# A hybrid encoder layer: the first groups by pass, and two gate blocks moved from attention into a twelfth seven-product pair

### Which function is being tuned?

```python
def _layer(x, ...):                       # 1024 prompt rows, then the same for 32 sample rows
    z = x @ w["w_in"]                     # (1024) -> 6416 columns
    gq, gk, gv, gr, ga, sq, sk, sv, mq, gl = jnp.split(z, SPLIT_AT, axis=-1)
    log_a = jax.nn.log_sigmoid(ga @ w["w_gla_a2"] + w["b_gla_a"]) / GLA_TAU
    o_a, gla_s = gla_chunked(gq * GLA_DK ** -0.5, gk, gv, log_a, gla_s0, 64)   # 4 heads of 128
    y_a = (rms_norm(o_a, w["gla_norm_g"]) * jax.nn.silu(gr)) @ w["w_br_gla"]
    y_b = swa(partial_rope(sq), partial_rope(sk), sv, w["swa_sinks"]) @ w["w_br_swa"]  # window 128
    y_c = mem_attention(mq, mem_k, mem_v) @ w["w_br_mem"]                      # 256 memory tokens
    g_a, g_b, g_c = jnp.split(jax.nn.sigmoid(gl + w["b_gate"]), 3, axis=-1)
    x = layer_norm(ALPHA * x + (g_a * y_a + g_b * y_b + g_c * y_c) @ w["w_o"], ...)
    f, conv_new = conv_ffn(x, conv_hist, w["w_up"], w["conv_w"], w["conv_b"], w["w_down"])
    return layer_norm(ALPHA * x + f, ...), ...
```

### What was edited?

The first two groups of the first dense block are computed pass by pass (eight matmuls of hi by hi, then hi by lo, then lo by hi), and tiles of x are turned between them in another order; fewer filler matmuls stand ahead of them. The return of z before GLA comes in three transfers instead of two. NZ goes from 11 to 12: two gate blocks that were fill in attention become a twelfth pair, attention keeps 18 slices instead of 24, and each of its steps gets six of a slice's eight parts (`ATT_UNITS`). Attention's middle steps are unrolled.

```diff
-NZ = 11
+NZ = 12
+Z_LAST = (NZ - 1) % 2
-Z_GATES = (12, 14, 6, 8)
+Z_GATES = (12, 14, 6, 8, 22)
+ATT_UNITS = 6
...
+    def att_units(i, j):
+        first = (6 * i + j - 3) * ATT_UNITS
+        return [divmod(u, KD) for u in range(first, first + ATT_UNITS)]
+    def att_fill(i, j):
+        ends = [s for s, k in att_units(i, j) if k == KD - 1 and s >= 0]
+        return ends[0] if ends else None
...
         sp.wait_ge(q.z_back, 16)
-        z_again(2 * P, TT)
+        z_again(2 * P, 4 * P)
...
                 if f < NFILL:
                     fill_load(f)
+                    if f == 2:
+                        z_again(4 * P, TT)
...
-        last = gate_loop(T_GATE_B // 2, 16, 4, gate_st2, PS_GATE_B)
+        last = gate_loop(T_GATE_B // 2, 16, 3, gate_st2, PS_GATE_B)
...
+        def slice_by_pass(s, t, beside):
+            c, w = GROUPS[s]
+            for n_, (a, x) in enumerate(((w_hi, act_hi), (w_hi, act_lo), (w_lo, act_hi))):
+                if n_ == 0:
+                    pe.wait_ge(q.w_split_hi, 1)
+                    pe.wait_ge(q.x_hi_done, x_hi_count(t))
+                if n_ == 1:
+                    pe.wait_ge(q.x_lo_done, x_lo_count(t))
+                if n_ == 2:
+                    tile_start(0, 0)
+                for k in range(KD):
+                    last = pe.matmul(bank(s)[:, 0:w], a[0][:, k, :], x[:, k, c:c + w], start=n_ == 0 and k == 0,
+                                     stop=n_ == 2 and k == KD - 1, skip_group_check=True)
+                    if (n_, k) in beside:
+                        x_turn(beside[n_, k])
+            last.then_inc(q.proj_done, 1)
+        zeros(8)
         pe.wait_ge(q.consts, 16)
-        for t in range(3):
-            x_turn(t)
-        for _ in range(24):
+        x_turn(0)
+        x_turn(1)
+        zeros(6)
+        x_turn(2)
+        for _ in range(16):
             pe.transpose(bank(0)[:, 0:P], ident[:, :], ident[:, :])
-        tile_start(0, 0)
-        pe.wait_ge(q.x_lo_done, x_lo_count(2))
-        proj_slice(0, 0, 0, 0, {0: lambda: x_turn(3), 2: lambda: x_turn(4), 4: lambda: x_turn(5)})
-        pe.wait_ge(q.x_lo_done, x_lo_count(5))
-        proj_slice(1, 1, 0, 1, {1: lambda: x_turn(6), 3: lambda: x_turn(7), 5: lambda: x_turn(8)})
+        slice_by_pass(0, 2, {(0, 3): 3, (1, 3): 4, (2, 3): 5})
+        slice_by_pass(1, 5, {(0, 3): 6, (1, 1): 7, (2, 1): 8})
...
         def gate_slice_b(i, j, beside=None):
-            if j % 3 == 0:
-                tile_start(i + (T_GATE_B // 2 + j // 3 - 1), 1 - j // 3)
-            proj_slice(i * 6 + (PS_GATE_B + j - 3), (PS_GATE_B + j - 3) % 2, 1 - j // 3, j % 3, beside)
+            for n_, (s, k) in enumerate(att_units(i, j)):
+                slot, (c, w) = s // 3 % 2, GROUPS[s % 3]
+                out = bank((PS_GATE_B + s) % 2)[:, 0:w]
+                if k == 0:
+                    if s % 3 == 0:
+                        tile_start((T_GATE_B + s // 3) // 2, slot)
+                    pe.wait_ge(q.proj_free, PS_GATE_B + s - 1)
+                last = product(out, w_hi[slot][:, k, :], w_lo[slot][:, k, :], act_hi[:, k, c:c + w], act_lo[:, k, c:c + w],
+                               k == 0, k == KD - 1)
+                if k == KD - 1:
+                    last.then_inc(q.proj_done, 1)
...
         x_out(0, act_hi)
         x_out(1, act_hi)
+        x_out(0, xf)
         x_out(2, act_hi)
         split_hi(0, 0)
-        x_out(0, xf)
         x_out(1, xf)
...
```

More of the change, by code:

```diff
@@ L85 @@
 T_GATE_B = T_MQ + 10
-T_MERGE = T_MQ + 18
-T_WO = T_MQ + 30
-T_FFN = T_MQ + 38
+T_MERGE = T_MQ + 16
+T_WO = T_MQ + 28
+T_FFN = T_MQ + 36
 PW0, PW1, PBG, PW2, PCB, PGN, PHI = 0, NF * 2, NF * 4, NF * 4 + 24, NF * 6 + 24, NF * 8 + 24, NF * 8 + 25
@@ L505, in program @@
     BRANCHES = (2, 0, 1)
-    PS_Z, PS_G, PS_GA, PS_FILL, PS_MQ, PS_MQ_B, PS_MK, PS_MV, PS_GATE_B, PS_END = 6, 9, 11, 15, 57, 60, 63, 65, 67, 91
+    PS_Z, PS_G, PS_GA, PS_FILL, PS_MQ, PS_MQ_B, PS_MK, PS_MV, PS_GATE_B, PS_END = 6, 9, 11, 15, 57, 60, 63, 65, 67, 85
     q = Semaphores(sem)
@@ L532, in x_hi_count @@
     def x_hi_count(t):
-        return (1, 2, 3, 6, 8, 10, 13, 14, 15)[t]
+        return (1, 2, 4, 6, 8, 9, 12, 14, 15)[t]
     def x_lo_count(t):
@@ L540, in x_f_done @@
     def x_f_done(engine, t):
-        engine.wait_ge(q.x_hi_done, (4, 5, 7, 9, 11, 12, 16, 17, 18)[t])
+        engine.wait_ge(q.x_hi_done, (3, 5, 7, 10, 11, 13, 16, 17, 18)[t])
     def fill_slice(t, place):
@@ L594, in raw_count @@
         if par:
-            return 384 if isinstance(c, int) and c < 2 else c * 32 + 352
+            return 448 if isinstance(c, int) and c < 2 else c * 32 + 416
         return 32 * (W0 + 1) if isinstance(c, int) and c < 2 else c * 16 + 32 * (W0 + 1)
@@ L617, in program @@
     b_landed = [raw_b_landed, gate_landed[0], gate_landed[1], gate_stored[0], gate_stored[1], gate_stored[2]]
-    B_BASE = (raw_count(LAST, 1), 192, 192, 16 * (10 + NFILL), 16 * (10 + NFILL), 16 * (10 + NFILL))
+    B_BASE = (raw_count(LAST, 1), 192, 192, 16 * (8 + NFILL), 16 * (8 + NFILL), 16 * (8 + NFILL))
     B_RAWS = (1, 2, 1, 2, 1, 0, 0, 1, 1)
@@ L825, in _ @@
                     sp.wait_ge(gate_stored[gi], 16 * 10)
-                sp.wait_ge(q.z_back, 32)
+                sp.wait_ge(q.z_back, 48)
                 sp.dma_start(z[:, 0:6, 0:6 * P], gates[A_KEEP:A_KEEP + 6, :, 0:6 * P].rearrange("r p c -> p r c")).then_inc(q.z_back, 16)
@@ L872, in _ @@
         mem_tile(3)
-        sp.wait_ge(q.z_back, 96)
+        sp.wait_ge(q.z_back, 112)
         sp.wait_ge(q.rope_done, 1)
@@ L912, in _ @@
         merge_tile(T_MERGE // 2, 1, BRANCHES[1], 0)
-        last(3, (0,))
+        last(2, (0,))
         sp.wait_ge(q.staged, 2 * NT + 2)
@@ L916, in _ @@
         gate_back(0)
-        last(3, (1,))
+        last(2, (1,))
         for s in range(3):
-            sp.wait_ge(gate_stored[s], 16 * (10 + NFILL))
+            sp.wait_ge(gate_stored[s], 16 * (8 + NFILL))
         for k in range(12):
@@ L1112, in _ @@
         gla_gate(0)
-        pool.wait_ge(q.z_back, 32)
+        pool.wait_ge(q.z_back, 48)
         with pool.Fori(1, NT) as t:
@@ L1139, in att_stage @@
             pool.tensor_copy(mqs[b][:, :, 0:w], z[:, 4:8, bass.ds(c, w)]).then_inc(q.staged, 1)
-        pool.wait_ge(q.z_back, 96)
+        pool.wait_ge(q.z_back, 112)
         pool.wait_ge(rot_landed[0], 16 * 8)
@@ L1350, in _, with zeros @@
         pe.wait_ge(q.cleared, 1)
-        for _ in range(17):
-            pe.matmul(bank(0)[:, 0:P], z_sum[0][:, 0, :], z_sum[0][:, 1, :], start=True, stop=True)
-        pe.wait_ge(q.consts, 16)
-        for t in range(3):
-            x_turn(t)
-        for _ in range(24):
-            pe.transpose(bank(0)[:, 0:P], ident[:, :], ident[:, :])
-        tile_start(0, 0)
-        pe.wait_ge(q.x_lo_done, x_lo_count(2))
-        proj_slice(0, 0, 0, 0, {0: lambda: x_turn(3), 2: lambda: x_turn(4), 4: lambda: x_turn(5)})
-        pe.wait_ge(q.x_lo_done, x_lo_count(5))
-        proj_slice(1, 1, 0, 1, {1: lambda: x_turn(6), 3: lambda: x_turn(7), 5: lambda: x_turn(8)})
+        def zeros(n):
+            for _ in range(n):
+                pe.matmul(bank(0)[:, 0:P], z_sum[0][:, 0, :], z_sum[0][:, 1, :], start=True, stop=True)
+        def slice_by_pass(s, t, beside):
[15 more added lines that the diff above has]
+        zeros(8)
+        pe.wait_ge(q.consts, 16)
+        x_turn(0)
[3 more added lines that the diff above has]
+        for _ in range(16):
+            pe.transpose(bank(0)[:, 0:P], ident[:, :], ident[:, :])
+        slice_by_pass(0, 2, {(0, 3): 3, (1, 3): 4, (2, 3): 5})
+        slice_by_pass(1, 5, {(0, 3): 6, (1, 1): 7, (2, 1): 8})
         pe.wait_ge(q.x_lo_done, x_lo_count(8))
@@ L1384, in _ @@
         z_pair(1, 1, 1)
-        with pe.Fori(1, NZ // 2) as i:
+        with pe.Fori(1, (NZ - 1) // 2) as i:
             z_pair(i * 2, 0)
             z_pair(i * 2 + 1, 1)
-        z_pair(NZ - 1, 0)
+        z_pair(NZ - 2, 0)
+        z_pair(NZ - 1, Z_LAST)
         tile_start(1, 0)
@@ L1393, in _ @@
         for gi in range(3):
-            proj_slice(PS_Z + gi, 3 + 4 * (gi % 2), 0, gi)
+            proj_slice(PS_Z + gi, bank_a(1 - Z_LAST, gi % 2), 0, gi)
         for s in range(2):
@@ L1617, in gate_slice_b @@
         def gate_slice_b(i, j, beside=None):
-            if j % 3 == 0:
-                tile_start(i + (T_GATE_B // 2 + j // 3 - 1), 1 - j // 3)
-            proj_slice(i * 6 + (PS_GATE_B + j - 3), (PS_GATE_B + j - 3) % 2, 1 - j // 3, j % 3, beside)
+            for n_, (s, k) in enumerate(att_units(i, j)):
[9 more added lines that the diff above has]
+                    last.then_inc(q.proj_done, 1)
+                if beside and n_ in beside:
+                    beside[n_]()
         def att_steps(i, first, last):
@@ L1649, in _ @@
         att_steps(0, True, False)
-        with pe.Fori(1, NT // 2 - 1) as i:
+        for i in range(1, NT // 2 - 1):
             att_steps(i, False, False)
@@ L1991, in _ @@
         x_out(4, act_hi)
+        x_out(5, act_hi)
         x_out(3, xf)
```

(57 more changed lines are left out.)

### What does the profiler show before the change?

The page is one execution under the profiler, slowest core; times in us unless marked ns, Lnnn a source line. Parts: engine busy times, 40 slices in busy tenths (PEclk is TensorE's granted clock), DMA queues, the critical chain, the costliest instruction groups (busy, mean ns, idle before and its releaser), DMA issues.

```text
span 1723.8 us, 32867 instructions
## 1 busy us (share of the span) xinstructions
PE 1696.0 (98%) x12437; PEld 1637.0 (95%) x12437; DVE 1144.6 (66%) x1671; ACT 774.9 (45%) x1493; POOL 308.1 (18%) x399
## 2 busy tenths in 40 slices
PE   9999999999999999999999999999999999999997
PEld 8999999999999799889997889999999999999997
DVE  6656552565754766657656698777777777777686
ACT  6433332444443555564332155445544545544552
POOL 0144441000001200000000104333333332000023
PEclk9999999999999999999999999999999999999999
DMA  5565658422426411114465433222222222788532
GB/s 167 162 220 198 206 208 273 156 80 71 154 78 196 136 51 46 50 61 143 135 185 204 122 77 97 75 74 74 74 75 86 85 74 87 269 306 250 195 112 89
DMA packets 194839, 232.70 MB, mean 135 GB/s; under 512 B 22037, under 2 KB 144214, under 8 KB 194742
## 3 DMA queue, kind: packets, MB, share of 16 engines
q1 hardware_dynamic: 186534, 201.66, 37.4%
q0 software_dynamic: 8208, 29.72, 4.9%
HBM read 170.69 MB, written 60.07 MB: 134 GB/s over the span
## 4 chain that ended last, share of the span: by engine, by line
PE 62%; DVE 4%; issue 2%; ACT 1%; DMA 1%; SPq 1%; POOL 1%; POOLq 0%; ACTq 0%; DVEq 0%
PE banks L1792 24%; PE banks L1847 12%; PE banks L1266 5%; PE banks L1268 5%; PE banks L1267 5%; PE banks L1725 4%; PE banks L1562 1%; PE banks L1579 1%; PE banks L1574 1%; PE banks L1542 1%; PE banks L1547 1%; DMA kpad<-gates_scratch 1%; DVE wo L2965 0%; PE banks L1758 0%; DVE ln_st L3028 0%
## 5 line engine op out<-in xcount | busy, mean ns | idle before, releaser
L1266 PE MATMUL banks<-act_hi,w_hi 128*128 128x352 f32 (+1 forms) x672 | 224.6, 334 | 4.4 <-ACT gate_st L2067 2.1
L1792 PE MATMUL banks<-x_free_r,a_hi 128*128 128x256 f32 x1232 | 226.7, 282 | 2.0 <-ACT x_free L2405 1.5
L1268 PE MATMUL banks<-act_hi,w_lo 128*128 128x352 f32 (+1 forms) x672 | 218.5, 325 | 0.0
L1267 PE MATMUL banks<-act_lo,w_hi 128*128 128x352 f32 (+1 forms) x672 | 218.4, 325 | 0.0
L1792 PEld LDWEIGHTS banks<-x_free_r,a_hi 128*128 128x128 f32 x1232 | 190.2, 188 | 2.7 <-issue 2.0
L1792 PE MATMUL banks<-xs_hi,a_hi 128*128 128x274 f32 x616 | 178.8, 290 | 2.0 <-DVE xs_lo L3102 1.4
L1792 PE MATMUL banks<-xs_lo,a_hi 128*128 128x274 f32 x616 | 178.4, 290 | 0.0
L1792 PE MATMUL banks<-xs_hi,a_lo 128*128 128x274 f32 x616 | 178.3, 289 | 0.0
L1847 PE MATMUL banks<-b_hi,d_hi 128*128 128x238 f32 (+1 forms) x616 | 177.4, 288 | 0.3 <-DVE b_lo L3232 0.3
L1847 PE MATMUL banks<-b_hi,d_lo 128*128 128x238 f32 (+1 forms) x616 | 176.6, 287 | 0.0
L1847 PE MATMUL banks<-b_lo,d_hi 128*128 128x238 f32 (+1 forms) x616 | 176.4, 286 | 0.0
(11 more groups left out here) (364 smaller groups left out, 4332.6 us busy)
## 6 DMA issues: line engine op xcount, KB each, us to landing
w_raw<-in_w_in SPq DMA_DIRECT2D x80, 256.0 KB, 3.7
b_raw<-h_keep SPq DMA_DIRECT2D x77, 265.0 KB, 4.1
gate_in<-gates_scratch SPq DMA_DIRECT2D x24, 529.0 KB, 3.7
h_keep<-conv SPq DMA_DIRECT2D x22, 530.0 KB, 2.8
gates_scratch<-zu SPq DMA_DIRECT2D x11, 1058.0 KB, 7.3
s_buf<-in_w_down POOLq DMA_DIRECT2D x11, 1024.0 KB, 5.3
s_keep<-s_buf POOLq DMA_DIRECT2D x22, 512.0 KB, 6.8
w_raw<-in_w_up SPq DMA_DIRECT2D x44, 256.0 KB, 4.0
```

The lines of the kernel that those rows point to most:

```text
L1266: pe.matmul(out, hi, b_hi, start=start, stop=False)
L1267: pe.matmul(out, hi, b_lo, start=False, stop=False)
L1268: return pe.matmul(out, lo, b_hi, start=False, stop=stop)
L1792: last = pe.matmul(out, a[j][:, k, :], x[s][j][:, k, :], start=fresh and k == 0 and n_ == 0, stop=k == 3 and n_ == 2, skip_group_check=True)
```

### What were the times without the change?

| what | value |
|---|---|
| time, median of 3 runs | 1728.0 us |
| the profiled execution: time, span | 1725.59 us, 1723.8 us |
| TensorE busy | 1696.0 us (98%) |
| VectorE, ScalarE busy | 1144.6 us (66%), 774.9 us (45%) |
| granted TensorE clock, mean | 0.997 |
| TensorE waits for act_lo in the head | 0.9 us, once |
| TensorE waits for a gate eviction around the start of GLA | 2.1 us, two times |

### Did it help?

New time over old: 1.0032, so close to no change.

The changed kernel takes 1731.18 us (median of 20 runs, 1724.5 to 1739.61), the kernel before 1726.03 us (20 runs, 1723.39 to 1729.99): ratio 1.0032, 95% interval 1.0022 to 1.0041. It is slower by 0.3%. The predicted range (1723.5 to 1734.5 us) holds the time; the likeliest case, no measurable change, did not come.

A forecast was written before the change was run, and what follows sets the result against it. TensorE was taken to bound the kernel almost everywhere, with VectorE right behind; +20.5 us for the pair, -16.5 us in attention and -2.5 us at the head gave +1.5 us, so 1729.5 us, range 1723.5 to 1734.5 us.

The forecast's parts named there:

- likeliest case: Whole kernel: no measurable change, 1729.5 us, chance 0.48 of staying within 0.2%; faster 0.24, slower 0.28.
- The pair: Seven-product stage: the added twelfth block pair, 168 matmuls at the stage's pace, costs about 20.5 us.
- Attention's window steps: Seven attention groups: three steps take about 20.8 us, winning 2.1 us in each group.
- VectorE's 7.05 us chain: Attention: masking to masking takes 7.05 us per window unit, only gap 2.11 us; TensorE, needing about 6.1 us, will wait.
- memory unit: Attention: its VectorE chain is shorter than a window unit's, about 5.5 us.
- weight split: Attention: it adds up to 1 us in one step of four.
- The sample's steps: Three sample steps at attention's end: about 2 us won.
- The head and the return: Head: first product about 2 us earlier, 0.9 us wait gone, 2.5 us won; return in three pieces: nothing.

### Why the prediction held its range and missed its likeliest case

**What decided it.** The exchange of two gate blocks for a twelfth block pair loses time, some 8.6 us, and the two smaller parts (the first groups by pass, the return in three transfers) win about 3.1 us; together the kernel is 0.32% slower (1731.18 against 1726.03 us). For the exchange 4.0 us of loss were forecast, 20.5 us for the pair less 16.5 us won in attention. It loses more because attention gives back less: by the traces its seven groups of three steps give 13.2 us (160.6 to 147.4 us) where 14.7 us were counted, and the sample's three steps at its end lose 1.4 us where 2 us were to be won. VectorE's softmax chain sets the shortened steps: three of them take 20.9 us, and 20.1 us with a part of VectorE's division left out, while the same cut in the kernel before gives no measurable gain. In the sample's steps the thinner fill (three quarters of a dense slice in each step) lengthens one wait to 1.88 us, and in the profiled execution the granted clock falls to half from that wait on. With that wait taken away, by another order of work on VectorE alone, the ratio drops from 1.0032 to 1.0009.

**The pair: right.** It was priced at 20.5 us. From the first seven-product matmul to the dense slice behind the stage it is 249.27 us with twelve pairs (41.51 to 290.78 us, in the kernel with VectorE's work reordered) and 228.63 us with eleven (42.15 to 270.78 us, in the kernel before with the two smaller parts alone): 20.64 us.

**Attention's window steps: the mechanism right, the total by terms that cancel.** The prediction saw that VectorE's 7.05 us chain stands right behind TensorE and would take over, and put three steps at 20.8 us. They take 20.9 us; TensorE alone would need 19.9 us (22.87 us less three quarters of a slice of 3.99 us). Read by engine shares this is easy to miss, for VectorE was busy only 66% of the span before; its chain is full because it waits in order for ScalarE's exponentials (2.11 us of 7.05). VectorE in the changed kernel: a window unit's wait for the exponentials, the memory unit's first operation, and the next two maskings with the weight split between them:

```profile
648.36 0.16 DVE L2958 TENSOR_TENSOR sden<-ssum,sexp 128x4 f32<-128x4 f32 x1 [2.14 <-ACT sexp L2231]
...
651.11 1.23 DVE L2948 TENSOR_REDUCE smax<-banks 128x4 f32<-128x1024 f32 x1 [0.60 <-PE banks L1582]
...
657.18 1.22 DVE L2938 TENSOR_TENSOR prob<-banks,mask 128x1024 f32<-128x1024 f32 x1 [0.21 <-PE banks L1577]
...
659.97 1.22 DVE L2662 TENSOR_TENSOR w_lo<-w_raw,w_hi 128x1024 fp32r<-128x1024 f32 x1
...
664.24 1.22 DVE L2938 TENSOR_TENSOR prob<-banks,mask 128x1024 f32<-128x1024 f32 x1
```

The 20.8 us were partly luck. The prediction's own terms, two window units of 7.05 us, a memory unit of 5.5 us and at most 1 us of weight split, add up to 19.6 to 20.6 us. The memory unit takes 6.8 us (the masking at 643.35 us to the one at 657.18 us, less a window unit), 0.8 us of it waits for TensorE, and the weight split costs nothing: it stands in time that VectorE would spend waiting for the exponentials, and the unit that holds it still takes 7.06 us (657.18 to 664.24 us). Nor does every group win 2.1 us: the seven win between 1.4 and 2.6 us. Six slices of 3.99 us are 23.9 us, not the 23.5 us of the prediction.

**The sample's steps: the term that failed.** The prediction counted 2 us won there. From the memory values of the last prompt unit to those of the sample it is 20.62 us before and 22.06 us in the changed kernel, 1.4 us lost. The second step's values wait for a copy of 0.28 us that stands behind a 1.63 us subtraction on VectorE, and the subtraction waits for ScalarE. That chain does not get shorter when fill is taken away, so the wait grew from 0.92 to 1.88 us. With the subtraction put behind the copy, the same stretch takes 17.10 us, 3.5 us less than before the change. The Trainium skill, "TensorE: Matmul & The Clock Gate", section "Architectural detail: the array is 16× 32×32, not 1× 128×128", says that VectorE and ScalarE take their instructions strictly in order; the trace agrees, the copy, whose input TensorE had written by 759.4 us, starting at 762.06 us, as the subtraction (760.51 us, 1.63 us long) ends.

**The clock: no term at all.** The prediction's sum has none. In the profiled execution the clock was at 1.00 up to the 1.88 us wait, and at half for 17.1 us from that wait on. Over all runs the mean granted clock is 0.9947 against 0.9966 before; that difference times the span is 3.3 us, out of the 5.4 us between the mean times (1731.35 and 1725.95 us). This is an estimate, for the means also hold 7 to 10 us at half clock that every trace has behind TensorE's last matmul, where they cost nothing. Two runs tie the clock to the wait. With VectorE's work reordered, the changed kernel has 0.32 us of wait, no fall at this place and a mean clock of 0.9960. The kernel before with its 0.92 us wait lengthened to 2.4 us, and nothing else changed, takes 1730.36 us, 4.8 us more for 1.5 us of wait, at a mean clock of 0.9950. The wait is not the only thing that decides: the profiled execution of the kernel before was at half clock for 3.4 us in GLA, where TensorE had waited for at most 0.4 us in the 8 us ahead, and a wait of 2.78 us in another execution left the clock at 1.00. The Trainium skill, same page, section "Part 1: The HAM clock gate", says that TensorE's clock gate knows a half and a full rate and that the engine's own recent activity decides between them; the trace agrees with two levels, 0.50 and 1.00.

**The head and the return: right in sum, by other terms.** 2.5 us were predicted for the head (2 us and a wait of 0.9 us, which would be 2.9) and nothing for the return; alone the two parts measured 0.9982, about 3.1 us. With them the seven-product stage starts about 2.6 us earlier, but its first sums are not ready, and at the dense slice behind the stage 1.1 us are left (271.90 to 270.78 us). The return in three pieces was wrongly priced at nothing: the wait of 1.9 us for a gate eviction at the start of GLA (at 314.45 us before) is gone in the changed kernel's trace and in that of the two parts alone. It stands in all four traces with the return in two transfers (1.8 to 2.8 us) and in none of the four with three. (With these alone another wait for a gate eviction, at 279.70 us, takes 1.0 us, where the kernel before has 0.2 us.) The profile of the kernel before listed that wait; the prediction did not link it with the return. The two parts were run together, so their shares are read from traces alone.

**The sum.** +20.5 - 16.5 - 2.5 gave +1.5 us. The changed kernel without the long wait measures 1.0009, 1.6 us, with an interval from nothing to 3.5 us; that agrees with the sum, but would agree with others too. What the changed kernel has on top, 1.0032 against 1.0009 or 2 to 4 us, goes with the sample's wait and the clock behind it. That the range holds the time owes something to luck as well: the forecast started from 1728.0 us, the median of three runs, 2 us above the 1726.03 us of 20 runs, and the change was forecast at +1.5 us and measured at +5.2 us.

**What stays open.** Why the half clock lasted 17.1 us in one profiled execution and 3.4 us in another, after waits of 1.88 and 2.4 us, no run here settles. Untested is whether the short matmuls of the sample's steps, with less dense fill between them, bring the clock down along with the wait. The unrolling of attention's middle steps came with the exchange, and no run separates the two.

### What carries over to other kernels?

Before fill is moved out of a stage of dependent steps, measure the second engine's chain from one of its operations to the same operation of the next step, idle waits for a third engine included: that, and not its busy share, is the floor for the shortened step. Look at the step with the least slack by itself, above all where the stage ends and the order of work is another; an average over the stage hides it. A wait of one or two microseconds on TensorE can cost several times its length when the granted clock falls with it (here 1.5 us of added wait cost 4.8 us), so give each wait that the change lengthens a term of its own.

### What was not expected of the hardware?

The granted clock fell with waits of only 1.88 us, 2.4 us and 3.6 us, and stayed at half for 17.1, 3.4 and 6.8 us while TensorE was busy; seven waits of at most 1.0 us, one in each three attention steps, left it at 1.00 in the changed kernel's trace. But the length of a wait does not settle it. A wait of 2.78 us in GLA left the clock at 1.00 (the kernel before with VectorE's work reordered; first row), and in the kernel before the clock fell for 3.4 us with TensorE busy throughout (second row, a window), behind 24 matmuls of 32 columns in the last GLA tile. Four of the other seven traces have such a stretch of 3.4 us at that same place, and three have none there.

```profile
314.97 0.43 PE L1266 MATMUL banks<-act_hi,w_hi 128*128 128x354 f32 x1 [2.78 <-ACT gate_st L2067]
...
515.00:520.00 5.00, 5.00 (x24) 5.00 (x24) 1.33 (x5) 0.59 (x2) 0.79 (x1) 0.66 0.18 56
```

Removing a 0.92 us wait from the kernel before changed nothing that can be measured (ratio 0.9999, interval 0.9989 to 1.001), while adding 1.5 us to it cost 4.8 us (ratio 1.0028, interval 1.0014 to 1.0041).
